# Per-token scales sent to columns through DRAM, and three vector operations of the attention heads moved to later slots

## The chip, the cores and the metric

One core of a Trainium2 chip runs the whole program. The metric is the device time of one execution in microseconds, the lower the better. Times inside an execution are microseconds from its first instruction.

## What is computed

A two-layer bidirectional encoder is applied with the same weights to 1024 tokens (prompt) and to 512 tokens (sample). The model width is 1024 and everything is fp32. Cut to what matters here:

```python
def rms_norm(x, g): return x * rsqrt(mean(x * x, -1) + EPS) * g

def even_layer(x, ...):                     # layer 0
    proj = rms_norm(x, g_pre) @ w_in        # qa, ka, va, cq, ckv, kr, gate
    # group A: 8 heads of 64; three dilated windows (128,1), (512,4), (2048,16), with a bias
    #          -slope * distance, merged by their softmax denominators
    # group B: 8 heads of multi-head latent attention (64 + 32 rotary)
    y = concat(out_a, out_b) * silu(gate)
    return x + rms_norm(y @ w_out, g_post)

def odd_layer(x, ...):                      # layer 1
    proj = rms_norm(x, g_pre) @ w_in        # q (16 heads), k, v (4 heads), gate
    # per-head rms_norm and 2-D rotary on q and k; dense softmax attention, 4 q heads per k head
    return x + rms_norm((o * silu(gate)) @ w_out, g_post)
```

The mean over the width gives each token one factor, 1/deviation. It multiplies every projection of that token.

## The kernel before

The engines' programs are written out by hand, one after the other for each engine, with semaphores between them. Tokens stand on the free axis (T = 1536, in three chunks of 512), features on the 128 partitions. Each fp32 operand is split into a high part and the rest, and each product is three matmuls (high by high, high by low, low by high). ScalarE copies the high part, VectorE or GpSimd subtracts it for the low one. The stages are: the projection of layer 0 (`entry`), its attention and output projection (`layer`), the projection of layer 1 (`inner`), its attention and output projection (`layer` again).

**The projections.** `entry` and `inner` run over units numbered n. A unit is one feature tile of 128 by one chunk of 512 tokens: 24 matmuls into one PSUM bank. A unit of q, k or gate is scaled as it leaves PSUM, by `rstd`, which holds the tokens' factors along the free axis, the same on every partition. A unit of values has tokens on the partitions (128 tokens by all value columns), so it needs the factors as columns, `rtok[128, 12]`: column i has the factors of token tile i. They are made by `token_scales` (line 475 in `entry`, line 1114 in `inner`): 12 matmuls that each turn 128 factors of one row of `rstd` into one column of a PSUM bank, which VectorE then copies to `rtok` (lines 807 and 1402). In `entry` TensorE does this after unit 11, far ahead of the values. In `inner` it does it after unit v0 - 1 = 33, directly before the values (line 1142). There the last two sums of squares for the per-head norm stand in front of it (`head_sums`, line 1112), and the copy on VectorE stands in front of the `finish` and `low` steps of the last keys. After these steps in turn ScalarE and GpSimd split the value weights (lines 1188 and 1010).

SyncE issues all DMAs from one queue, in the order of its program: for each unit n the load of the weights that are needed two tiles later, then the store of a finished unit. It waits for that store's data.

**The attention.** A head is 10 slots s = 0 to 9 (slots are counted from 0 here). In a slot TensorE computes scores for 128 keys (`scores`), the products of probabilities and values of three slots earlier (`pv`), and two or three units of the next head's maxima (`max_unit`, lines 1852 and 1856). The units go alternately to two PSUM banks SM; each waits until VectorE has reduced the unit two before it. From slot 4 on there are two units a slot. VectorE's work in a slot is in the loop after `first.main.vector`:

```python
            if s == 4 and h > 0:
                normalise(h - 1, 1)          # divide the prompt outputs of head h - 1
            if s == 4 and h + 1 < NH:
                augment(h + 1, 0)            # -max of the next head's samples, as extra rows of Q
            if g > 0 and (g - 1) % NS in SLOW_LO:
                low(g - 1)                   # low part of the probabilities of slots 4 and 8
            if s in (GATE_SLOT, GATE_LOW) and h + 2 < NA:
                bias(h + 2, s // GATE_LOW)   # GATE_SLOT = 5, GATE_LOW = 9
```

Then come, in slots 3 and 5, the high part of the probabilities (`CAST`, line 2297), and the maxima (`maximum`, line 2177 for dilated heads, 2186 for others). `bias(h + 2, half)` (line 2153) computes half of a 128 x 1280 table `Bhi` for the dilated head after next. It is there for h = 0 to 5. `augment(h + 1, 0)` (line 2198) is there for every head but the last of a layer; `scores` of head h + 1 waits for it at its slot 0. In heads 8 to 14 of both layers slot 5 also has `gate` (line 2225) and slot 9 `low_part` (line 2231), for the output projection.

## Time and profile before

| | |
|---|---|
| median of 3 runs | 2092.11 us (2091.8 to 2093.96) |
| the profiled execution | 2093.32 us, of it the span 2091.5 us |
| TensorE busy | 2035.7 us (97% of the span) |
| VectorE, ScalarE, GpSimd busy | 1214.3, 1124.2, 942.8 us |
| granted TensorE clock, mean | 0.992 of full speed |
| moved by DMA | 261 MB, 125 GB/s |

The span is the time from the first to the last instruction of the profiled execution. The difference to its own time, 1.8 us, is start and end. A matmul's start stands for when the array takes it up; the ends are modelled. A granted clock of 1.00 is 2.4 GHz, of 0.50 it is 1.2 GHz. A unit of a projection takes some 5.4 us, a slot some 2.9 us.

### The profile page before, as it was taken

Reading aid. Unit: us, or ns where it says so; the run is one execution under the profiler, and the core shown is the slowest. Engines: PE = TensorE matmul, PEld = TensorE weight load, DVE = VectorE, ACT = ScalarE, POOL = GpSimd, SP = SyncE. Lnnn points to the kernel's source line nnn. Section 1 sums busy time; section 2 is a strip of 40 time slices with the busy share of each in tenths; the row PEclk is TensorE's granted clock in tenths of the full one; section 3 lists DMA queues with packets and bytes.
Section 4 is the critical chain, followed back from the end, with each engine's and each line's share of the span. In section 5 each row is a group of like instructions: output and inputs, shape, how many; then the busy total and the mean of one; then the engine's idle time right before and its main releaser. Section 6 shows DMA issues by size and latency. Waiting matters only on the chain.

```text
span 2091.5 us, 25195 instructions
## 1 busy us (share of the span) xinstructions
PE 2035.7 (97%) x9334; PEld 1628.9 (78%) x9334; DVE 1214.3 (58%) x1922; ACT 1124.2 (54%) x1422; POOL 942.8 (45%) x479
## 2 busy tenths in 40 slices
PE   8999998999999999999999999999999999999997
PEld 6878886888888877777887667888777777777885
DVE  5332135335666666663559778424477777776454
ACT  6142234435566667665446444243577777778431
POOL 1222224434545555555102566423576666667401
PEclk9999999999999999999999999999999999999999
DMA  5133469627655754734335223263233343332534
GB/s 193 42 126 123 157 237 334 163 69 152 126 111 113 174 116 91 159 79 154 121 116 183 101 101 116 86 184 100 73 74 81 75 120 72 78 78 88 171 110 152
DMA packets 167898, 261.34 MB, mean 125 GB/s; under 512 B 75536, under 2 KB 84368, under 8 KB 167776
## 3 DMA queue, kind: packets, MB, share of 16 engines
q1 hardware_dynamic: 167776, 259.73, 43.6%
q8 instruction: 74, 1.21, 0.2%
q14 instruction: 48, 0.39, 0.1%
HBM read 161.77 MB, written 97.91 MB: 124 GB/s over the span
## 4 chain that ended last, share of the span: by engine, by line
PE 88%; DVE 5%; ACT 3%; issue 2%; POOL 2%; DMA 1%; SPq 0%; DVEq 0%; ACTq 0%; POOLq 0%
PE SA L1930 11%; PE OP L1976 9%; PE SM L2029 5%; PE SA L534 5%; PE OP L534 5%; PE SM L1856 5%; PE OP L1983 5%; PE SA L2029 5%; PE SA L1078 4%; PE OP L1078 4%; PE OS L534 3%; PE OS L1078 2%; PE OS L2029 2%; PE OS L1976 2%; PE MT L1078 1%
## 5 line engine op out<-in xcount | busy, mean ns | idle before, releaser
L2386 POOL TENSOR_TENSOR c_PL<-c_PF,c_PH 128x1024 fp32r<-128x1024 f32 x128 | 307.3, 2407 | 142.5 <-ACT c_PH L2106 72.5
L2386 POOL TENSOR_TENSOR ab_PL<-ab_PF,ab_PH 128x1024 fp32r<-128x1024 f32 (+3 forms) x128 | 264.2, 2067 | 195.1 <-ACT ab_PH L2106 130.5
L2103 ACT ACTIVATE ab_PF<-SA 128x1024 f32<-128x1024 f32 (+3 forms) x160 | 143.6, 898 | 164.0 <-PE SA L1891 90.7
L2103 ACT ACTIVATE c_PF<-SA 128x1024 f32<-128x1024 f32 x160 | 164.5, 1028 | 89.2 <-PE SA L1930 88.8
L2186 DVE TENSOR_REDUCE c_MH<-SM 128x1 f32<-128x512 f32 x256 | 171.1, 686 | 69.7 <-PE SM L1856 69.1
L421 POOL TENSOR_TENSOR e_wl<-e_raw,e_wh 128x1024 fp32r<-128x1024 f32 (+1 forms) x31 | 73.0, 2354 | 197.2 <-ACT e_wh L603 197.2
L2106 ACT ACTIVATE c_PH<-c_PF 128x1024 fp32r<-128x1024 f32 x128 | 135.8, 1061 | 4.1
L1930 PE MATMUL SA<-c_Q,c_KA 128*128 128x512 f32 x320 | 127.9, 400 | 3.3 <-ACT c_PF L2103 3.3
L1856 PE MATMUL SM<-c_KA,c_Q 128*128 128x512 f32 x320 | 126.2, 396 | 2.4 <-DVE c_MH L2186 2.4
L1930 PE MATMUL SA<-c_Q,c_KB 72*128 72x512 f32 x320 | 127.0, 397 | 0.0
L2177 DVE CUSTOM_DVE_ANT_0 ab_BS<-SM,ab_Bhi 128x512 f32<-128x512 f32 (+1 forms) x192 | 86.0, 465 | 70.0 <-PE SM L1852 69.6
L1010 POOL TENSOR_TENSOR n_wl<-n_raw,n_wh 128x1024 fp32r<-128x1024 f32 (+1 forms) x24 | 53.1, 2214 | 156.8 <-ACT n_wh L1188 156.8
L2106 ACT ACTIVATE ab_PH<-ab_PF 128x1024 fp32r<-128x1024 f32 (+3 forms) x128 | 119.7, 935 | 4.1
L2186 DVE TENSOR_REDUCE ab_MH<-SM 128x1 f32<-128x512 f32 x128 | 85.5, 686 | 49.1 <-PE SM L1856 47.5
L1930 PE MATMUL SA<-ab_Q,ab_KA 96*128 96x512 f32 x320 | 101.4, 398 | 0.1
L1976 PE MATMUL OP<-c_PH,c_VL 128*64 128x512 f32 x256 | 101.3, 396 | 0.0
L1976 PE MATMUL OP<-c_PH,c_VH 128*128 128x512 f32 x256 | 101.1, 395 | 0.0
L1976 PE MATMUL OP<-ab_PH,ab_VH 128*128 128x512 f32 (+2 forms) x256 | 92.6, 362 | 0.0
L1976 PE MATMUL OP<-ab_PH,ab_VL 128*64 128x512 f32 (+2 forms) x256 | 85.8, 356 | 0.0
L1856 PEld LDWEIGHTS SM<-c_KA,c_Q 128*128 128x128 f32 x320 | 60.1, 188 | 29.8 <-DVE c_MH L2186 7.9
L1983 PE MATMUL OP<-c_PL,c_VH 128*128 128x512 f32 x256 | 80.0, 394 | 0.0
L1930 PEld LDWEIGHTS SA<-c_Q,c_KA 128*128 128x128 f32 x320 | 60.5, 189 | 20.3 <-ACT c_PF L2103 5.4
(513 smaller groups left out, 5867.5 us busy)
## 6 DMA issues: line engine op xcount, KB each, us to landing
c_Q<-qC_hi SPq DMA_DIRECT2D x32, 384.0 KB, 5.2
e_raw<-in_w_tiles SPq DMA_DIRECT2D x20, 512.0 KB, 4.1
n_raw<-in_w_tiles SPq DMA_DIRECT2D x20, 512.0 KB, 3.8
e_XF<-in_xT SPq DMA_DIRECT2D x12, 512.0 KB, 10.3
silu_gate<-e_ta SPq DMA_DIRECT2D x24, 256.0 KB, 2.1
ab_Q<-qA_hi SPq DMA_DIRECT2D x16, 384.0 KB, 5.5
ab_G<-silu_gate SPq DMA_DIRECT2D x24, 256.0 KB, 3.9
ab_res<-in_xT SPq DMA_DIRECT2D x24, 256.0 KB, 2.9
```

The costliest lines, as they stand in the source:

```text
L534: mm = nc.tensor.matmul(out, a[b][:, ks], x[:, k, cols(c)], start=(k + i == 0), stop=(k == KT - 1 and i == 2))
L1078: mm = nc.tensor.matmul(out, a[b][:, ks], x[c][k][:], start=(k + i == 0), stop=(k == KT - 1 and i == 2))
L1856: nc.tensor.matmul(SM[:, x * CH:(x + 1) * CH], Q1[h % 3][0:n, q0:q0 + P], keys(h)[0][0:n, k0:k0 + CH], start=True, stop=True).then_inc(m_r ...
L1930: mm = nc.tensor.matmul(out, w, y, start=(i == 0), stop=(i == len(mms) - 1))
L1976: nc.tensor.matmul(out[0:r], w[:, kt, :], PH[p][:, pc], start=(st and i == 0), stop=False, skip_group_check=h < NA)
L1983: mm = nc.tensor.matmul(out, vh[:, kt, :], PL[p][:, pc], start=False, stop=(en or h < NA), skip_group_check=h < NA)
L2029: mm = nc.tensor.matmul(bank_of(n, last), w[t][:, ks], y, start=(k + i == 0), stop=(k == KT - 1 and i == 2))
L2103: nc.scalar.activation(used(PF[p], h, s), used(SA, h, s), ACT.Exp).then_inc(e_done, 1)
L2106: nc.scalar.activation(used(PH[p], h, s), used(PF[p], h, s), ACT.Copy).then_inc(p_hi[0], 1)
L2177: nc.vector.tensor_tensor_reduce(out=BS[:, x * CH:x * CH + n], in0=SM[:, x * CH:x * CH + n], in1=table.bitcast(F32), scale=1.0, scalar=-3. ...
L2186: nc.vector.reduce_max(dst, src, axis=AX_X).then_inc(m_done, 1)
L2386: nc.gpsimd.tensor_tensor(used(PL[p], h, s), used(PF[p], h, s), used(PH[p], h, s).bitcast(F32), ALU.subtract).then_inc(p_lo[0], 1)
```

## The change

1. `token_scales` is gone from both projections, with the VectorE copies and TensorE's waits. Instead SyncE writes row 0 of `rstd` (1536 numbers) to DRAM and reads it back turned into columns of `rtok`. In `entry` the write stands before the load of unit 12, and four reads (2 x 128 x 4 and 2 x 128 x 2 elements) stand before the load of unit 16. In `inner` the write stands at the end of unit 10 and one read (128 x 12 elements) at the end of unit 12, ahead of 83 semaphore clears.
2. `bias(h + 2, 0)` and `bias(h + 2, 1)` move from the front of slots 5 and 9 to the ends of slots 7 and 8 (counted from 1: of the 8th and the 9th).
3. `augment(h + 1, 0)` moves from slot 4 to the end of slot 7, ahead of the bias half.

```diff
         sp.dma_start(sin[:], A["sinB"]).then_inc(tab_in, 16)
         for n in range(N):
+            if n == 12:
+                sp.wait_ge(rstd_ready, NC)
+                sp.dma_start(S["tok0"], rstd[0:1, :]).then_inc(tok_ready, 16)
+            if n == 16:
+                sp.wait_ge(tok_ready, 16)
+                for t0, count, i in ((0, 4, 0), (SEQ, 2, 8)):
+                    for side in range(2):
+                        src = S["tok0"][:, t0:t0 + 256 * count].rearrange("o (m p s) -> s (o p) m", p=P, s=2)[side]
+                        sp.dma_start(rtok[:, i + side * count:i + (side + 1) * count], src,
+                                     allow_slow_non_contiguous=True).then_inc(tok_done, 16)
             for w in begins[n]:
...
         def latent_square_sum(j):
             c, q = STAT[j]
-            if j == 0:
-                pe.wait_ge(tok_done, 1)
             if q == 0:
...
                 pe.wait_ge(l_sq, 3 * c + 3)
             square_sum(NC + j, sq[q][:])
-
-        def token_scales():
-
-            pe.wait_ge(rstd_ready, NC)
-            pe.wait_ge(deviation, NC)
-            for i in range(TT):
-                mm = nc.tensor.matmul(sums[NC % 2][:, i:i + 1], rstd[0:1, token_tile(i)], ones[0:1, 0:1],
-                                      start=True, stop=True)
-            mm.then_inc(tok_ready, 1)
 
...
             if n in (6, 8):
                 x_square_sum(n // 2 - 2)
-            if n == 11:
-                token_scales()
             if 0 <= n - STAT0 - 1 < 12 and (n - STAT0) % 2 == 1:
...
                 act.wait_ge(mm_done, n + 1)
                 if kind[n] == "value":
-                    act.wait_ge(tok_done, 1)
+                    act.wait_ge(tok_done, 64)
                 scale = rtok[:, U[n][2]:U[n][2] + 1] if kind[n] == "value" else scale_b if kind[n] == "qB" else 1.0
...
                 dve.wait_ge(hi_done, i + 1)
                 if name == "value":
-                    dve.wait_ge(tok_done, 1)
+                    dve.wait_ge(tok_done, 64)
                 scale = rtok[:, c:c + 1] if name == "value" else scale_b if name == "qB" else 1.0
...
             if n - LAG in ropes:
                 low(n - LAG)
-            if n == 12:
-                dve.wait_ge(tok_ready, 1)
-                nc.vector.tensor_copy(rtok[:], sums[NC % 2][:, 0:TT]).then_inc(tok_done, 1)
             j = (n - STAT0) // 2
...
             if n - 1 in gates:
                 store_gate(gates.index(n - 1))
+            if n == 10:
+                sp.wait_ge(rstd_ready, NC)
+                sp.dma_start(S["tok1"], rstd[0:1, :]).then_inc(tok_ready, 16)
             if n == 12:
+                sp.wait_ge(tok_ready, 16)
+                sp.dma_start(rtok[:], S["tok1"].rearrange("o (i p) -> (o p) i", p=P),
+                             allow_slow_non_contiguous=True).then_inc(tok_done, 16)
                 before.y_stored(sp)
...
             nc.tensor.matmul(sums[i % 2], sel[:], tsq[i % 2][:], start=True, stop=True).then_inc(q_sum, 1)
 
-        def token_scales():
-
-            pe.wait_ge(rstd_ready, NC)
-            pe.wait_ge(acc_read, v0 - 1)
-            for i in range(TT):
-                mm = nc.tensor.matmul(bank(v0 + 4)[:, i:i + 1], rstd[0:1, i * P:(i + 1) * P], ones[0:1, 0:1],
-                                      start=True, stop=True)
-            mm.then_inc(tok_ready, 1)
-
         def values(n0):
...
                     if q == 0 and i % 2 == 0:
                         pe.wait_ge(acc_read, n0 + i // 2 - 5)
-                    if q == 0 and i == 8:
-                        pe.wait_ge(tok_done, 1)
                     c, tok = token_tile(i)
...
                         n, (n - 3 + n // CATCH,) if n > 8 else ()):
                     head_sums(m)
-            if n == v0 - 1:
-                token_scales()
             if n >= gate0:
...
                 return
             act.wait_ge(mm_done, n + 1)
-            act.wait_ge(tok_done, 1)
+            act.wait_ge(tok_done, 16)
             for i in range(2):
...
         c = U[n][2]
         if kind[n] == "value":
-            dve.wait_ge(tok_done, 1)
+            dve.wait_ge(tok_done, 16)
             dve.wait_ge(hi_done, len(qk) + 2 * (n - v0) + 2)
...
                 for k in range(1, KT)[3 * (n - 1):3 * n]:
                     add_square(dve, 2, k)
-            if n == v0 - 1:
-                dve.wait_ge(tok_ready, 1)
-                nc.vector.tensor_copy(rtok[:], bank(v0 + 4)[:, 0:TT]).then_inc(tok_done, 1)
             if n - 1 in qk and n != v0:
...
             if s == 4 and h > 0:
                 normalise(h - 1, 1)
-            if s == 4 and h + 1 < NH:
-                augment(h + 1, 0)
             if g > 0 and (g - 1) % NS in SLOW_LO:
                 low(g - 1)
-            if s in (GATE_SLOT, GATE_LOW) and h + 2 < NA:
-                bias(h + 2, s // GATE_LOW)
             if s == GATE_SLOT and gate_of(h) is not None:
...
             for u in units[some:]:
                 maximum(h + 1, u)
+            if s == 7 and h + 1 < NH:
+                augment(h + 1, 0)
+            if s in (7, 8) and h + 2 < NA:
+                bias(h + 2, s - 7)
             if s == 2 and h + 1 < NA:
...
     S = {"O": scratch("att_out", [32 * HD, T]),
          "X1": scratch("x_mid", [D, T]),
+         "tok0": scratch("token_scale0", [1, T]), "tok1": scratch("token_scale1", [1, T]),
          "gate0": scratch("silu_gate0", [D, T]), "gate1": scratch("silu_gate1", [D, T])}
```

VectorE in slots 4 and 5 of dilated head 1 (`ab_Q` is written by `augment`, `ab_Bhi_211` from `ab_BD` by `bias`, `ab_BF` by the low bias, `ISA ab_BS,ab_MH` is a maximum of 512 or fewer columns with its small read-out row), before:

```order
L2204 TENSOR_TENSOR ab_Q_99<-MT,ab_negsel 8x512
L2177 ISA ab_BS,ab_MH<-SM,ab_Bhi_213 128x512
L2177 ISA ab_MH 128x1
L2164 SCALAR_TENSOR_TENSOR ab_BF<-ab_BD,ab_slope,ab_BL 128x384
L2177 ISA ab_BS,ab_MH<-SM,ab_Bhi_213 128x192
L2177 ISA ab_MH 128x1
L2214 TENSOR_TENSOR ab_PL_117<-ab_PF_109,ab_PH_113 128x704
L2158 SCALAR_TENSOR_TENSOR ab_Bhi_211<-ab_BD,ab_slope,ab_BL 128x640
L2297 CAST ab_PH_114<-ab_PF_110 128x672
```

and changed:

```order
L2161 ISA ab_BS,ab_MH<-SM,ab_Bhi_213 128x512
L2161 ISA ab_MH 128x1
L2148 SCALAR_TENSOR_TENSOR ab_BF<-ab_BD,ab_slope,ab_BL 128x384
L2161 ISA ab_BS,ab_MH<-SM,ab_Bhi_213 128x192
L2161 ISA ab_MH 128x1
L2198 TENSOR_TENSOR ab_PL_117<-ab_PF_109,ab_PH_113 128x704
L2277 CAST ab_PH_114<-ab_PF_110 128x672
```

The first and the last but one of the nine rows are gone from here.

VectorE from the last maximum of slot 7 to the first of slot 9 of the same head, before:

```order
L2177 ISA ab_BS,ab_MH<-SM,ab_Bhi_213 128x192
L2177 ISA ab_MH 128x1
L2177 ISA ab_BS,ab_MH<-SM,ab_Bhi_213 128x512
L2177 ISA ab_MH 128x1
L2177 ISA ab_BS,ab_MH<-SM,ab_Bhi_213 128x192
L2177 ISA ab_MH 128x1
L2214 TENSOR_TENSOR ab_PL_117<-ab_PF_109,ab_PH_113 128x704
L2158 SCALAR_TENSOR_TENSOR ab_Bhi_211<-ab_BD,ab_slope,ab_BL 128x640
L2177 ISA ab_BS,ab_MH<-SM,ab_Bhi_213 128x512
```

and changed:

```order
L2161 ISA ab_BS,ab_MH<-SM,ab_Bhi_213 128x192
L2161 ISA ab_MH 128x1
L2188 TENSOR_TENSOR ab_Q_99<-MT,ab_negsel 8x512
L2142 SCALAR_TENSOR_TENSOR ab_Bhi_211<-ab_BD,ab_slope,ab_BL 128x640
L2161 ISA ab_BS,ab_MH<-SM,ab_Bhi_213 128x512
L2161 ISA ab_MH 128x1
L2161 ISA ab_BS,ab_MH<-SM,ab_Bhi_213 128x192
L2161 ISA ab_MH 128x1
L2142 SCALAR_TENSOR_TENSOR ab_Bhi_211<-ab_BD,ab_slope,ab_BL 128x640
L2198 TENSOR_TENSOR ab_PL_117<-ab_PF_109,ab_PH_113 128x704
L2161 ISA ab_BS,ab_MH<-SM,ab_Bhi_213 128x512
```

`augment` and the first bias half now stand between slots 7 and 8. The second half has changed places with the low part of slot 8.

TensorE in `inner` at the turn from keys to values (`n_tsq` by `n_headsel` are the head sums), before:

```order
L1078 MATMUL MT<-n_XH_239,n_wl_270 128x512
L1112 MATMUL SM<-n_tsq_290,n_headsel 128x512
L1112 MATMUL SM<-n_tsq_289,n_headsel 128x512
L1119 MATMUL OS<-ones,n_rstd 128x1 x12
L1142 MATMUL SA<-n_wh_267,n_XH_216 128x256
```

and changed:

```order
L1078 MATMUL MT<-n_XH_239,n_wl_270 128x512
L1112 MATMUL SM<-n_tsq_290,n_headsel 128x512
L1112 MATMUL SM<-n_tsq_289,n_headsel 128x512
L1131 MATMUL SA<-n_wh_267,n_XH_216 128x256
L1131 MATMUL SA<-n_wh_267,n_XL_240 128x256
```

The twelve one-column products are gone; the first product of the values follows the head sums.

## Rows read from the trace of the kernel before

**Rows 1.** The page: busy time, share of the span and instructions of each engine.

```profile
PE 2035.7 (97%) x9334; PEld 1628.9 (78%) x9334; DVE 1214.3 (58%) x1922; ACT 1124.2 (54%) x1422; POOL 942.8 (45%) x479
```

**Rows 2.** Waits of TensorE: who waited for whom, us in total, times, longest.

```profile
PE SM L1852 <- DVE ab_MH L2177: 4.1, 6, 0.8
PE SA L534 <- POOL e_wl L421: 3.5, 1, 3.5
...
PE SM L1856 <- DVE c_MH L2186: 2.4, 7, 0.3
```

**Rows 3.** Timeline of TensorE in `entry` after unit 11: start, duration, instruction.

```profile
81.56 2.98 PE L480 MATMUL SM<-ones,e_rstd 1*128 1x1 f32 x24
84.47 0.50 PE L534 MATMUL SA<-e_XH,e_wh 128*128 128x512 f32 x1
```

**Rows 4.** Five stretches: length, busy of PE, PEld, DVE, ACT, POOL; PEclk, DMA, GB/s.

```profile
84.00:91.00 7.00, 7.00 (x27) 5.65 (x27) 0.00 (x0) 0.00 (x0) 3.68 (x3) 0.76 0.01 2
1158.00:1166.00 8.00, 5.95 (x18) 4.34 (x18) 5.17 (x6) 4.31 (x7) 5.78 (x4) 0.79 0.01 2
1188.00:1196.00 8.00, 6.52 (x28) 4.99 (x27) 6.62 (x7) 2.47 (x4) 5.18 (x3) 1.00 0.44 156
1243.00:1251.00 8.00, 6.04 (x18) 4.13 (x17) 6.08 (x7) 5.14 (x8) 5.47 (x4) 0.79 0.37 128
1337.50:1343.00 5.50, 5.50 (x30) 5.48 (x31) 3.54 (x5) 1.15 (x2) 2.54 (x3) 0.60 0.28 96
```

**Rows 5.** Timeline of TensorE in `inner`, from the head sums to the values.

```profile
1332.60 1.12 PE L1112 MATMUL SM<-n_tsq,n_headsel 128*128 128x512 f32 x2 [1.96 <-ACT n_tsq L1236]
1333.65 3.96 PE L1119 MATMUL OS<-ones,n_rstd 1*128 1x1 f32 x24
1337.54 0.58 PE L1142 MATMUL SA<-n_wh,n_XH 128*128 128x256 f32 x1
```

**Rows 6.** Timeline of GpSimd, and a stretch of the values at full clock.

```profile
1341.34 1.28 POOL L1010 TENSOR_TENSOR n_wl<-n_raw,n_wh 128x512 fp32r<-128x512 f32 x1 [2.59 <-ACT n_wh L1188]
```

```profile
1343.00:1348.00 5.00, 5.00 (x44) 5.00 (x43) 0.00 (x0) 0.00 (x0) 0.00 (x0) 1.00 0.32 104
```

**Rows 7.** Timeline of VectorE, dilated head 1, slots 4 and 5.

```profile
522.31 0.68 DVE L2204 TENSOR_TENSOR ab_Q<-MT,ab_negsel 8x512 fp32r<-8x512 f32 x1
...
524.45 1.71 DVE L2214 TENSOR_TENSOR ab_PL<-ab_PF,ab_PH 128x704 fp32r<-128x704 f32 x1
526.08 0.87 DVE L2158 SCALAR_TENSOR_TENSOR ab_Bhi<-ab_BD,ab_slope,ab_BL 128x640 fp32r<-128x640 f32 x1
...
527.29 0.68 DVE L2177 CUSTOM_DVE_ANT_0 ab_BS<-SM,ab_Bhi 128x512 f32<-128x512 f32 x1
```

**Rows 8.** Timeline of TensorE at the same slot 5.

```profile
528.03 0.50 PE L1852 MATMUL SM<-ab_KA,ab_Q 128*128 128x512 f32 x1 [0.78 <-DVE ab_MH L2177]
```

**Rows 9.** Timeline of the same head: GpSimd in slot 7, VectorE's maxima of slots 7 and 8.

```profile
531.88 1.71 POOL L2386 TENSOR_TENSOR ab_PL<-ab_PF,ab_PH 128x704 fp32r<-128x704 f32 x1 [1.20 <-ACT ab_PH L2106]
```

```profile
531.12 0.69 DVE L2177 CUSTOM_DVE_ANT_0 ab_BS<-SM,ab_Bhi 128x512 f32<-128x512 f32 x1 [1.03 <-PE SM L1852]
...
533.66 0.69 DVE L2177 CUSTOM_DVE_ANT_0 ab_BS<-SM,ab_Bhi 128x512 f32<-128x512 f32 x1 [1.56 <-PE SM L1852]
```

**Rows 10.** Timeline of a head of layer 1: VectorE in slot 8, TensorE in slot 5.

```profile
1882.07 1.38 DVE L2186 TENSOR_REDUCE c_MH<-SM 128x1 f32<-128x512 f32 x2 [1.40 <-PE SM L1856]
```

```profile
1875.94 0.50 PE L1856 MATMUL SM<-c_KA,c_Q 128*128 128x512 f32 x1 [0.34 <-DVE c_MH L2186]
```

**Rows 11.** DMA issues: tensors, count, KB each, median us from issue to landing.

```profile
n_raw<-in_w_tiles SPq DMA_DIRECT2D x20, 512.0 KB, 3.8
...
c_VH<-vC_hi SPq DMA_DIRECT2D x4, 384.0 KB, 4.4
```

**Rows 12.** Timeline in `inner`: SyncE's store in unit 12, ScalarE's split of the load behind it.

```profile
1206.99 0.43 SPq L963 DMA_DIRECT2D qC_lo<-n_sl  x1
```

```profile
1225.89 1.05 ACT L1188 ACTIVATE n_wh<-n_raw 128x1024 fp32r<-128x1024 f32 x1
```

## The prediction

> **What bounds the kernel now.** I read the busy times first: TensorE works for 97% of the span [rows 1]. So only two things can pay: work taken off TensorE, and an idle moment of TensorE that ends earlier. I then read the waits of TensorE. Two of them belong to VectorE's reduction of the maxima: 4.1 us in six waits in the dilated heads, 2.4 us in seven in layer 1 [rows 2]. The timelines came next. They show where TensorE runs the products that the change takes out [rows 3, 5] and where it waits for VectorE [rows 8, 10]. Last I read the granted clock around these places [rows 4], since a stretch at half clock costs time that no wait shows.
>
> **Part 1: the token scales in the first projection.** The twelve products are 24 passes, and TensorE spends 84.47 - 81.56 = 2.9 us on them [rows 3]. They stand alone in its order and nothing waits in front of or behind them, so all of the 2.9 us goes. Behind them the clock falls: over the 7 us from 84 to 91 the granted clock averages 0.76 with TensorE busy throughout [rows 4]. It is at one of two levels, 2.4 or 1.2 GHz, so 0.24 x 7 = 1.7 us were lost. What TensorE did before the fall were these one-column products. Without them it runs full products all through, so I take the 1.7 us as gained too. Bounds for that term: 0 and 1.7. Sum 4.6.
>
> What comes in their place is SyncE's. The factors are needed by the values, eight feature tiles later. The write costs a queue entry. The reads move 1536 single elements; the nearest row is a load of 384 KB in 1536 runs of 256 bytes, which lands after 4.4 us [rows 11]. I take 4.4 us, between about 2 us (if bytes count) and several times 4.4. Nothing on TensorE's path waits for any of it here.
>
> **Part 2: the token scales in the second projection.** TensorE starts them at 1333.65 and the values at 1337.54, so 3.9 us of its time go [rows 5]. The clock is halved again: 0.60 over the 5.5 us from 1337.5, which cost 0.4 x 5.5 = 2.2 us of the values [rows 4]. Here not all of it goes, because TensorE also stands idle for 1.96 us before the head sums [rows 5], and that idle time stays. The same idle time stands near 1158 and 1243. Behind both the granted clock averages 0.79 over 8 us, which is 1.7 us lost; behind a shorter idle time, of 1.5 us, near 1188 it stays at 1.00 [rows 4]. So I expect a half-clock stretch of 1.7 us cost to stay and count 2.2 - 1.7 = 0.5, with 0 and 2.2 as ends. Sum 4.4.
>
> Does another wait take its place? The values' second quarter needs a weight that GpSimd has split at 1341.34 + 1.28 = 1342.6 [rows 6]. The values would now begin at 1333.7. A quarter is 72 matmuls, and 44 take 5 us [rows 6], so it ends 8.2 us later, at 1341.9. That would be a wait of 0.7 us at most, but the removed copy held VectorE up ahead of the steps that release this split, and a half-clock stretch delays TensorE as well. I count 0.
>
> The read of the columns enters SyncE's queue behind the store at 1206.99 [rows 12], ahead of the load of a weight tile. That tile lands 3.8 us after its issue [rows 11] and is split at 1225.89 [rows 12]. The slack is 1225.9 - 3.8 - 1207.4 = 14.7 us, against the 4.4 of the read. Cost 0.
>
> **Part 3: the dilated heads.** In slot 5 TensorE waits 0.78 us for a maximum [rows 8]. VectorE is late because slot 4 holds `augment` (0.68 us), then the low part (1.71 us), and slot 5 begins with the bias half (0.87 us) ahead of the cast and the maximum at 527.29 [rows 7]. Without the two moved ones VectorE is up to 1.5 us earlier, about twice the wait. The low part itself can't begin before its input, but the bias half alone (0.87) covers the 0.78. Heads 1 to 5 have both the bias and the division in slot 4, which is 5 x 0.78 = 3.9 us; they are most of the 4.1 of [rows 2].
>
> At their new place, before the maximum at 533.66, VectorE was idle for 1.56 us [rows 9], and the two moved operations need 0.68 + 0.87 = 1.55. But GpSimd runs from 531.88 to 533.59 [rows 9], and VectorE's operations on two SBUF tensors seem to wait for it: the low part of 704 columns took 1.71 us at 524.45 [rows 7], where GpSimd had started on the low bias just before. So the bias half may end at 533.59 + 0.87 = 534.5, 0.8 us late. These slots follow one another after 533.66 - 531.12 = 2.5 us [rows 9]; the reduction takes 0.69 of it and starts some 0.5 after its matmul, so 1.3 us of delay are free before TensorE, which writes this bank again a slot later, has to wait. I count nothing. The second half only changes places with the low part of slot 8. That is needed three slots later.
>
> **Part 4: layer 1.** Heads 8 to 14 show seven waits of 0.34 in slot 5 [rows 2, 10], with `augment` in slot 4, as long as in the dilated heads (0.68 us) [rows 7]. At the end of slot 7 VectorE is idle for 1.40 us [rows 10], so it fits. Gain 7 x 0.34 = 2.4 us. The scores that need it come two slots later. In layer 0 the latent heads show no such wait, so moving `augment` there gives nothing.
>
> **Sum.** 2.9 + 1.7 + 3.9 + 0.5 + 3.9 + 2.4 = 15.3 us. The profiled execution took 2093.3, so 2078.0 against it; the median of the runs is 1.2 lower, which gives **2076.8 us**.
>
> **A rule that speaks against this change.** The single elements are priced above by a row with as many runs. The Trainium skill (DMA: Bandwidth & Descriptors, Rules for kernel authors) advises against turning data by a plain DMA with a rearranged access pattern and names a 19-fold difference to the hardware transpose. If that factor stood on the 4.4 us, an estimate from that page would be 84 us for the read, and the sum would turn to 2076.8 + 84 - 14.7 = 2146. No row of this trace has a run of 4 bytes.
>
> **The rivals.**
> 1. VectorE is late anyway, now at the ends of slots 7 and 8. For it speaks GpSimd's operation at 531.88 [rows 9]: if the bias half has to wait for the whole of it, 0.68 + 1.71 + 0.87 = 3.3 us stand where 1.56 were free, 1.7 us late where 1.3 cost nothing, and a new wait of some 0.4 us appears in each of six heads, 2.4 us. With none of the 6.3 of parts 3 and 4 gained that gives 2076.8 + 6.3 + 2.4 = 2085.5. Against it: the idle times in rows 9 and 10.
> 2. The time off TensorE comes back as a wait for split weights: TensorE already waits 3.5 us for one at the end of the first projection [rows 2], which could eat 3.5 of part 1, and 0.7 of part 2 (above). If both happen: 2081.0. Against it: the chain to that weight itself starts from TensorE's progress.
> 3. Slower: the read of single elements in `inner` holds the DMA queues so long that the weight tile behind it comes late. It decides from 14.7 us on, 3.3 times the 4.4 of rows 11, and it outweighs the gain of 15.3 from 30 us on. At 40 us: 2076.8 + 40 - 14.7 = 2102.1. For it: tiny runs, no row that prices them.
> 4. No difference: the same read takes 26 to 34 us, or parts 1 and 2 only uncover the clock's fall elsewhere.
>
> **How the numbers follow.** The forecast has 0.68, rival 1 has 0.14, rival 2 has 0.08, rival 3 has 0.05, rival 4 has 0.05. Some 0.2% (4.2 us) is what a measurement of this kernel can tell from no change. The first three are faster by more than that: 0.90. Same 0.05, slower 0.05. The range: downward, no half-clock stretch behind the idle time in `inner` (1.7 less) and one stretch less elsewhere by chance (1.7 less) give 2073.4, so 2073.5. Upward it takes in rivals 1 and 2 up to 2085.5, so 2086.
>
> **What would show it.** Right: no one-column products; at the turn to the values 0 to 1 us between head sums and values; no 0.78 us waits in the dilated heads and no 0.34 us ones in layer 1; clock 1.00 behind unit 11 of `entry`. Wrong: new waits of TensorE on `ab_MH` in slots 8 or 9, a read of `rtok` that lands after more than 14.7 us, a wait for `n_wl` of over 1 us behind the 13th unit.

## The result

The changed kernel takes **2072.97 us** (median of 4 runs, 2071.03 to 2074.5), the kernel before 2092.32 (4 runs, 2091.8 to 2093.96). The ratio is 0.9906, with a 95% interval of 0.9889 to 0.9923. The gain is 19.35 us, where 15.3 were forecast; 2072.97 lies just below the range, which began at 2073.5. The profiled execution took 2073.06 with a span of 2071.3.

### The profile page after: what moved, and what is told of

Read it like the earlier page. It is cut to its first block, busy times and chain, and to the rows that moved or that the text cites. A ratio compares the mean times of both kernels' runs of the same rounds, so it can differ in the third digit from the quotient of the medians.

```text
span 2071.3 us, 25101 instructions
## 1 busy us (share of the span) xinstructions
PE 2019.8 (98%) x9286; PEld 1618.1 (78%) x9286; DVE 1222.9 (59%) x1920; ACT 1124.4 (54%) x1422; POOL 945.3 (46%) x479
## 4 chain that ended last, share of the span: by engine, by line
PE 89%; ACT 3%; DVE 3%; POOL 2%; issue 1%; DMA 1%; DVEq 0%; SPq 0%; ACTq 0%; POOLq 0%
PE SA L1914 13%; PE OP L1960 10%; PE SM L1840 5%; PE SM L2013 5%; PE SA L533 5%; PE OP L1967 5%; PE OP L533 5%; PE SA L2013 5%; PE OP L1078 4%; PE SA L1078 3%; PE OS L533 3%; PE OS L1960 3%; PE OS L1078 2%; PE OS L2013 2%; PE SM L1836 2%
## 5 line engine op out<-in xcount | busy, mean ns | idle before, releaser
L1039 POOL TENSOR_TENSOR n_ta<-n_ta,n_table 128x512 f32<-128x512 f32 x30 | 43.1, 1437 | 74.2 <-ACT n_tsq L1223 65.5
## 6 DMA issues: line engine op xcount, KB each, us to landing
e_XF<-in_xT SPq DMA_DIRECT2D x12, 512.0 KB, 10.6
```

## The profile after

The busy times of the page, after, against [rows 1]. TensorE has 48 instructions and 16 us less, VectorE 9 us more with two instructions less.

```profile
PE 2019.8 (98%) x9286; PEld 1618.1 (78%) x9286; DVE 1222.9 (59%) x1920; ACT 1124.4 (54%) x1422; POOL 945.3 (46%) x479
```

The waits of TensorE, after, against [rows 2]. Both waits for the maxima, of `ab_MH` and `c_MH`, are gone from the list. `e_wl` stands as it was, at 3.5.

```profile
PE SM L1112 <- ACT n_tsq L1223: 6.0, 3, 2.0
PE OP L1078 <- POOL n_wl L1010: 3.7, 2, 2.6
PE SA L533 <- POOL e_wl L431: 3.5, 1, 3.5
PE SA L1914 <- ACT c_PF L2087: 3.3, 6, 0.7
```

Three stretches of the changed kernel (columns as in [rows 4]): behind unit 11 of `entry`, behind the idle time near 1235, and from the turn to the values on. In the first and the third the clock was lost before; now it stands at 1.00.

```profile
80.80:87.80 7.00, 7.00 (x33) 5.79 (x32) 2.34 (x5) 1.26 (x2) 4.88 (x3) 1.00 0.00 0
1233.00:1241.00 8.00, 6.04 (x17) 3.82 (x16) 6.08 (x7) 5.14 (x8) 5.26 (x3) 0.79 0.37 124
1323.30:1331.30 8.00, 8.00 (x65) 7.72 (x64) 7.79 (x8) 3.56 (x6) 7.23 (x5) 1.00 0.19 73
```

The turn in the timeline of TensorE, against [rows 5]. The same 1.96 us of idle time stand ahead of the two head sums, and the values follow at once.

```profile
1322.81 1.12 PE L1112 MATMUL SM<-n_tsq,n_headsel 128*128 128x512 f32 x2 [1.96 <-ACT n_tsq L1223]
1323.37 0.68 PE L1131 MATMUL SA<-n_wh,n_XH 128*128 128x256 f32 x1
```

Dilated head 1 on VectorE, against [rows 7, 9]: the ends of slots 7 and 8 with the maxima between them, and GpSimd's operation of the same time. The two moved operations stand behind one another, the bias half takes 1.42 us instead of 0.87, and the maximum of the next slot follows without idle time.

```profile
524.94 0.68 DVE L2188 TENSOR_TENSOR ab_Q<-MT,ab_negsel 8x512 fp32r<-8x512 f32 x1
525.65 1.42 DVE L2142 SCALAR_TENSOR_TENSOR ab_Bhi<-ab_BD,ab_slope,ab_BL 128x640 fp32r<-128x640 f32 x1
527.00 0.68 DVE L2161 CUSTOM_DVE_ANT_0 ab_BS<-SM,ab_Bhi 128x512 f32<-128x512 f32 x1
...
527.88 0.87 DVE L2142 SCALAR_TENSOR_TENSOR ab_Bhi<-ab_BD,ab_slope,ab_BL 128x640 fp32r<-128x640 f32 x1
528.68 0.88 DVE L2198 TENSOR_TENSOR ab_PL<-ab_PF,ab_PH 128x704 fp32r<-128x704 f32 x1
529.49 0.68 DVE L2161 CUSTOM_DVE_ANT_0 ab_BS<-SM,ab_Bhi 128x512 f32<-128x512 f32 x1
```

```profile
524.69 1.71 POOL L2370 TENSOR_TENSOR ab_PL<-ab_PF,ab_PH 128x704 fp32r<-128x704 f32 x1 [1.00 <-ACT ab_PH L2090]
```

The reads of the columns among the DMA issues (columns as in [rows 11]).

```profile
e_rtok<-token_scale SPq DMA_DIRECT2D x2, 2.0 KB, 2.2
e_rtok<-token_scale SPq DMA_DIRECT2D x2, 1.0 KB, 2.1
n_rtok<-token_scale SPq DMA_DIRECT2D x1, 6.0 KB, 2.9
```

**Where the time went.** I matched each instruction of TensorE in one trace with the same one in the other, and subtracted the starts. This difference is called the lag; it falls where a kernel gains on the one before. The changed kernel gains in four places; of the rest of its -20.27, +1.7 stands early in `inner` and -1.3 outside the columns, most of that between 320 and 500. The table gives the change of the lag over each stretch of the kernel before, for the changed kernel and for the six kernels of experiments 1 to 6. Each row is one profiled execution of its kernel.

| difference to before, us | entry, 81 to 92 | dilated heads, 500 to 673 | turn of `inner`, 1329 to 1344 | heads of layer 1, 1720 to 1906 | early `inner`, 1150 to 1256 | all |
|---|---|---|---|---|---|---|
| the change | -4.75 | -5.52 | -6.02 | -4.33 | +1.67 | -20.27 |
| tokens alone | -4.76 | -0.47 | -6.02 | 0 | -1.50 | -11.94 |
| attention alone | 0 | -5.48 | +1.57 | -4.33 | -0.23 | -10.15 |
| bias halves alone | +1.52 | -4.25 | 0 | 0 | +1.25 | -2.58 |
| augment alone | +1.50 | -3.36 | +1.57 | -4.33 | +0.28 | -2.41 |
| tokens of entry alone | -4.75 | -0.67 | 0 | 0 | +1.47 | -4.28 |
| tokens of inner alone | -0.04 | -0.73 | -6.00 | 0 | +0.17 | -7.44 |

The three rows without a change of the dilated heads still show -0.5 to -0.7 there, so that much belongs to the execution of before that was profiled, and the heads' own part is about 5.0. The entries of +1.5 and +1.57 in the columns of `entry` and of the turn are half-clock stretches that are 3.4 us longer. Of the 1.2 us between 320 and 500, 0.35 are the sixth, shorter wait of [rows 2]; the rest differs by as much among kernels with the same attention (the whole part is -0.1 to -1.3 in the changed kernel and experiments 2, 7 and 8).

The early part of `inner` follows from where the clock falls. In all 13 profiles that keep the order of the head sums there is one half-clock stretch at an idle time of TensorE between 1150 and 1190. Where it comes at the first one, ahead of the head sums near 1160 (7 profiles, the kernel before among them), TensorE then waits 1.4 to 1.5 us for `n_wl`. Where it doesn't (6, the changed kernel among them), TensorE comes sooner, waits 2.6 to 2.7 us, and the stretch stands behind this wait. So the sooner stretch costs next to nothing and the later one some 1.5 us, though both last 3.4 us. A further 1.6 us is gained where no stretch stands behind the idle time near 1243. The two together give the entries of this column within 0.4 us. The wait before, the wait after, and the changed kernel's clock around it (columns as in [rows 4], where the row at 1158 has the clock before):

```profile
1189.74 0.50 PE L1078 MATMUL OP<-n_XH,n_wh 128*128 128x512 f32 x1 [1.48 <-POOL n_wl L1010]
```

```profile
1178.37 0.80 PE L1078 MATMUL OP<-n_XH,n_wh 128*128 128x512 f32 x1 [2.64 <-POOL n_wl L1010]
```

```profile
1176.00:1184.00 8.00, 5.63 (x18) 4.57 (x19) 7.70 (x10) 2.23 (x4) 5.69 (x3) 0.79 0.49 174
```

The executions of one kernel differ in the same way: augment alone took from 2082.95 us at a mean clock of 0.993 to 2090.91 at 0.990, and the latter is the one in the table, 6.3 us above its median.

## The experiments

**1 and 2. The change in two halves.** The first leaves the attention as it was before, the second the token scales.

```diff
+            if s == 4 and h + 1 < NH:
+                augment(h + 1, 0)
...
+            if s in (GATE_SLOT, GATE_LOW) and h + 2 < NA:
+                bias(h + 2, s // GATE_LOW)
...
-            if s == 7 and h + 1 < NH:
-                augment(h + 1, 0)
-            if s in (7, 8) and h + 2 < NA:
-                bias(h + 2, s - 7)
```

> Both projections as in the change, the attention loop as before. Theory A (the four parts add, and a wait of TensorE costs more than its idle time shows): the tokens' part is 4.5 us in the first projection and about 5.9 in the second, some 10 us below before, 2082. Theory B (the sizes of the prediction: the attention moves give 6.3): the tokens' part must then hold the rest of the measured 19.4 us, 13 us, 2079. In this profile the waits of 0.78 and 0.34 us in the heads must stand as before.

> Projections as before, both moves in the attention. Theory A: 5 to 6 us in the dilated heads and 4.3 in layer 1, some 10 us below before, 2082. Theory B: 3.9 + 2.4 = 6.3 us, 2086.

Measured: tokens alone 2083.4 us (2080.96 to 2083.96), ratio 0.9952 [0.994, 0.9965]; attention alone 2083.41 (2082.11 to 2084.37), 0.9956 [0.9943, 0.9968]. Against the 2092.3 beside them each half brings 8.9 us. I had 9.0 for the tokens and 6.3 for the attention. By the times the forecast's shortfall is all in the attention; the traces show one in the second projection as well (the table's third column). Tokens alone lies nearer to theory A than to B; attention alone lies between the two (2082 and 2086), and for it the trace decides, with 5.48 and 4.33 us in the heads. The two halves add up to 17.8 of the 19.4 us by their medians and to 22.1 of 20.3 in the traces; both differences are of the size that the clock moves from one execution to the next.

**3 and 4. The attention's two moves, each alone.**

```diff
-            if s in (GATE_SLOT, GATE_LOW) and h + 2 < NA:
-                bias(h + 2, s // GATE_LOW)
...
+            if s in (7, 8) and h + 2 < NA:
+                bias(h + 2, s - 7)
```

```diff
-            if s == 4 and h + 1 < NH:
-                augment(h + 1, 0)
...
+            if s == 7 and h + 1 < NH:
+                augment(h + 1, 0)
```

> Only the two bias halves move; augment stays in slot 4. Theory A: the bias half alone (0.87 us) covers the idle 0.78 but not the whole loss of a head of about 1.0, so some 4 to 5 us in the dilated heads, nothing in layer 1, 2087 to 2088. Theory B: exactly 3.9 us, 2088.4, and the same 0.34 us waits in layer 1.

> Only augment moves (0.68 us out of slot 4); the bias halves stay. Theory A: 7 x 0.61 = 4.3 us in layer 1, and in the dilated heads a wait of 0.1 to 0.3 us is left, 3 to 5 us gained there: 7 to 9 us in all, 2083.5 to 2085.5. Theory B: 2.4 us in layer 1 and 5 x 0.68 = 3.4 in the dilated heads: 5.8 us, 2086.5.

Measured: bias halves alone 2089.83 (2086.15 to 2091.87, 11 runs), 0.9986 [0.9977, 0.9994]; augment alone 2084.66 (2082.95 to 2090.91), 0.9961 [0.9947, 0.9974]. Augment alone came as theory A had it, 7.7 us below before. Bias alone brings 2.5 us, less than either theory had expected (4 to 5, and 3.9); its trace has the gain in the heads, and against it half-clock stretches that cost 1.52 and 1.25 us in the projections. With augment alone the wait in the dilated heads is left at 0.2 us a head, as the waits of TensorE show, against 0.8 in [rows 2]; the waits for `c_MH` are gone.

```profile
PE SM L1852 <- DVE ab_MH L2177: 1.1, 6, 0.2
```

In the dilated heads either move alone gives most of the gain: at each of the five heads the matmul that waited starts 0.94 us sooner behind the one ahead with both moves, 0.80 with the bias halves and 0.59 with augment. That the bias half alone covers the wait was in the prediction. All of layer 1's 4.33 us come from augment.

**5 and 6. The token scales of one projection alone.** One kernel has the `entry` hunks of the diff, the other the `inner` hunks; these two lines stand for them.

```diff
-            if n == 11:
-                token_scales()
```

```diff
-            if n == v0 - 1:
-                token_scales()
```

> Only the first projection gets its columns through DRAM. The one-column products (2.9 us) and the half-clock stretch behind them (1.6 us) go: 4.5 us below before, 2087.8. Rival: the half-clock stretch had another cause and comes back elsewhere: 2.9 us, 2089.4.

> Only the second projection gets its columns through DRAM. Theory A: 3.9 us of products and nearly the whole of the 2.2 us that the half clock cost: 5.9 us, 2086.4. Theory of the prediction: a half-clock stretch stays behind the idle time of TensorE before the head sums, in every run: 4.4 us, 2087.9. The profile shows which: the granted clock behind the three idle times of 2 us (before the sums of units 5, 18 and 32).

Measured: entry 2088.66 (2087.43 to 2089.86, 11 runs), 0.9984 [0.9975, 0.9993]; inner 2085.88 (2085.04 to 2087.26, 7 runs), 0.9972 [0.9962, 0.9983]. Against the 2092.2 beside them that is 3.5 and 6.3 us. Entry's time lies midway between what was expected (2087.8) and its rival (2089.4) and does not decide. The trace does: entry's part is 4.75 us, with no half-clock stretch behind unit 11, and 1.47 are lost again early in `inner`, where the stretch came late. Inner's part is 6.0. Behind the turn no half-clock stretch is left in either kernel that has inner's part. This stretch of the inner kernel holds the idle time and the ten microseconds around it at full clock:

```profile
1326.00:1336.00 10.00, 8.04 (x47) 6.30 (x47) 7.87 (x12) 4.42 (x7) 6.07 (x5) 1.00 0.27 105
```

**7. The products put back at another place.** The changed kernel with the 24 passes behind unit 30 of `entry`, their result unused.

```diff
+            if n == 30:
+                for i in range(TT):
+                    nc.tensor.matmul(sums[NC % 2][:, i:i + 1], rstd[0:1, token_tile(i)], ones[0:1, 0:1],
+                                     start=True, stop=True)
```

> The changed kernel with the twelve one-column products put back into the first projection, behind unit 30 in a stretch where TensorE has no idle time; their result is not used. If they alone halve the clock: 2.9 us of products and 1.7 of clock, 4.6 above the changed kernel, 2077.6, with a clock of 0.50 for a few us behind them. If not: 2.9 us, 2075.9, clock 1.00 throughout.

Measured: 2076.89 (2074.64 to 2077.3), 0.9926 [0.9913, 0.9938]. The time, 3.9 us above the changed kernel, lies between the two theories (2.9 and 4.6) and does not decide. The trace does: behind the products the clock stays at 1.00, and against the changed kernel the lag grows by 3.15 us only. A half-clock stretch of 3.4 us stands at another place, behind the idle time at the turn of `inner`:

```profile
1324.00:1332.00 8.00, 8.00 (x57) 8.00 (x56) 7.79 (x8) 3.10 (x5) 6.78 (x5) 0.79 0.27 103
```

**8. The second head sum of each pair made later.** At three places of `inner` two head sums stand behind one another and TensorE waits up to 2 us for the second one's square. This kernel puts the second sum behind the first products of the next unit.

```diff
+                    if q == 0 and i == 3:
+                        head_sums(v0 - 2)
...
+                    if i == 0 and n in (9, CATCH + 1):
+                        head_sums(5 if n == 9 else n - 3)
...
-                for m in {8: (4, 5), CATCH: (n - 3, n - 2), v0 - 1: (n - 2, n - 1)}.get(
+                for m in {8: (4,), CATCH: (n - 3,), v0 - 1: (n - 2,)}.get(
```

> The changed kernel with three head sums moved behind work of the next unit: that of unit 5 behind 9 matmuls of unit 9, that of unit 18 behind 9 of unit 21, that of unit 32 behind 18 matmuls of the values. Each of the three idle times of 2 us goes, and the half clock that follows some of them. If TensorE alone bounds these places: 3 x 2.3 = 6.9 us and up to 2 x 1.7 of clock, 2063 to 2066. If the split of the weights bounds the stretch around the first two (waits for n_wl of 1 to 2.6 us there), they grow and only the third pays: 2.3 to 4 us, 2069 to 2070.7.

Measured: **2069.98** (2068.87 to 2070.69), 0.9894 [0.9879, 0.9909], 3.0 us below the changed kernel and the fastest one here. Two waits took 3.2 of the 5.9 us of idle time. The one for `n_wl` behind unit 12 grew from 2.64 to 4.70 us, and at the second quarter of the values TensorE now waits for a split weight:

```profile
1179.24 0.80 PE L1078 MATMUL OP<-n_XH,n_wh 128*128 128x512 f32 x1 [4.70 <-POOL n_wl L1010]
...
1329.71 1.13 PE L1112 MATMUL SM<-n_tsq,n_headsel 128*128 128x512 f32 x2 [1.10 <-POOL n_wl L1010]
```

The second is the wait of rival 2: GpSimd's split starts at 1328.15 and takes 1.50. In the changed kernel it ends at 1329.95 + 1.54 = 1331.5, and the quarter there at 1332.4, so 0.9 us are spare. The number is the one expected if only the third place pays, but the traces share the gain otherwise: against the changed kernel 2.9 us are won between 1150 and 1256 and only 0.8 at the turn, and 1.1 are lost between 320 and 500. That it fits is partly luck.

**9. Twelve reads instead of one.** The changed kernel, the read of the columns in `inner` issued twelve times.

```diff
+                for r in range(12):
+                    sp.dma_start(rtok[:] if r == 0 else S["spare"][:, 12 * r:12 * r + 12],
+                                 S["tok1"].rearrange("o (i p) -> (o p) i", p=P),
+                                 allow_slow_non_contiguous=True).then_inc(tok_done, 16)
...
-            act.wait_ge(tok_done, 16)
+            act.wait_ge(tok_done, 192)
```

> The changed kernel with the read of the columns in inner issued twelve times in a row, eleven of them into spare memory. It puts a price on reads of single elements and tests the slack of 14.7 us that I gave the weight load behind them. In the changed kernel one read takes 0.46 us of issue and lands after 2.9 us. Theory A (each read costs its issue on the queue, and they overlap in flight): 11 x 0.46 = 5.1 us more ahead of the weight load, inside the slack, so the same 2073 within 1 us. Theory B (the reads land one after another, the weight load waits for them): 11 x 2.9 = 32 us, 17 us more than the slack, so about 2090.

Measured: 2079.04 (2078.62 to 2081.26), 0.9935 [0.9921, 0.995], 6.1 us more than the changed kernel. Neither theory holds. The timeline of SyncE shows the one read, then the eleven, and the weight load behind them:

```profile
1198.92 0.46 SPq L989 DMA_DIRECT2D n_rtok<-token_scale  x1
1199.42 12.01 SPq L989 DMA_DIRECT2D spare<-token_scale  x11
1216.94 0.34 SPq L936 DMA_DIRECT2D n_raw<-in_w_tiles  x1
```

Eleven reads in a row cost 12.01 us of issue, 1.09 each and not 0.46. The load comes 13.3 us later than in the changed kernel, where it is issued at 1203.68; this whole place is 1.3 us later here, so 12.0 are the reads' own. TensorE waits for its low part behind the head sums. In the changed kernel, and in the one before, it waits there too, but for 1.10 us; here for 3.97:

```profile
1220.69 0.50 PE L1078 MATMUL OP<-n_XH,n_wh 128*128 128x512 f32 x1 [1.10 <-POOL n_wl L1010]
```

```profile
1224.87 0.63 PE L1080 MATMUL OP<-n_XH,n_wh 128*128 128x512 f32 x1 [3.97 <-POOL n_wl L1012]
```

Behind this wait stands a half-clock stretch of 3.4 us (1225.1 to 1228.5), which no other kernel has there. The wait grew by 2.9 us, so the slack is 12.0 - 2.9 = 9.1 us, not 14.7; and 2.9 + 1.6 for the clock + the 1.3 from before this place are 5.8 of the 6.1. The trace of before would have told: its load of that tile is issued not behind the store of [rows 12] but at 1212.57, since 83 semaphore clears lie between, and no wait is seen there. From there the slack is 1225.9 - 3.8 - 1212.6 = 9.5 us.

```profile
1206.99 0.43 SPq L963 DMA_DIRECT2D qC_lo<-n_sl  x1
1212.57 0.33 SPq L942 DMA_DIRECT2D n_raw<-in_w_tiles  x1
```

**10 to 12. Where the clock falls behind one-column products.** All three are the changed kernel with the products put in again, as in experiment 7: behind unit 11, their old place, with the two waits that stood ahead of them; behind unit 12 without a wait; and behind unit 30 twice.

```diff
+            if n == 11:
+                pe.wait_ge(rstd_ready, NC)
+                pe.wait_ge(deviation, NC)
...
+            if n == 12:
...
+            if n == 30:
+                for _ in range(2):
```

> The changed kernel with the twelve products of the scales put back behind unit 11 of entry, their old place, their result unused. Nothing else of the change is undone. Theory A (the products and the fall of the clock behind them belong together at this place): a half-clock stretch of 3.4 or 6.8 us right behind them, 2.9 + 1.7 = 4.6 us or 6.3 us more, 2077.6 or 2079.3. Theory B (they cost only their own time, the clock's fall there has another cause, that is gone with the copy to the columns or with the waits for it): no half-clock stretch, 2.9 more, 2075.9.

> As before, but the products stand behind unit 12, one unit (10 us) later, and without a wait. If products of one column pull the clock down wherever they stand, a half-clock stretch follows them here; if it is a matter of where they fall in time, it follows in some kernels and not in others, as it was absent behind unit 30. Time 2075.9 without it, 2077.6 with it.

> The products stand twice, 5.8 us in all, behind unit 30 of entry, where once (2.9 us) no fall of the clock followed. If the length of the stretch of one-column products decides, the clock falls here: 2073 + 5.8 + 1.7 = 2080.5. If only the place decides, it stays at full speed: 2078.8.

Measured: unit 11 2076.8 (2076.22 to 2077.7), 0.9924 [0.9907, 0.994]; unit 12 2075.58 and twice behind unit 30 2087.28, one execution each. The three stretches behind the products, one of each kernel:

```profile
83.30:90.30 7.00, 7.00 (x21) 5.74 (x21) 0.00 (x0) 0.00 (x0) 3.83 (x3) 0.51 0.01 2
```

```profile
92.00:112.00 20.00, 20.00 (x88) 16.22 (x87) 7.79 (x12) 6.64 (x11) 2.38 (x1) 1.00 0.39 125
```

```profile
186.00:206.00 20.00, 20.00 (x91) 17.66 (x90) 2.08 (x4) 1.47 (x2) 2.39 (x1) 0.74 0.24 80
```

At unit 11 the clock is at half for 6.8 us, and against the changed kernel the lag grows by 6.3 us, which is 2.9 + 3.4. The time grew by 3.8 only, since this execution has its half-clock stretch early in `inner` at the cheap place and none near 1243, which gives 3.1 back. At unit 12 the clock stays at full, and 3.1 us are lost.

The double set starts at 189.75, the clock falls at 191.8 for 10.2 us, and the 48 passes take 8.78 us where two times 2.98 were due:

```profile
189.75 8.78 PE L591 MATMUL SM<-ones,e_rstd 1*128 1x1 f32 x48
```

```profile
189.75:191.75 2.00, 2.00 (x18) 2.00 (x18) 1.09 (x2) 0.63 (x1) 0.00 (x0) 1.00 0.47 176
191.85:198.50 6.65, 6.65 (x33) 6.64 (x32) 0.20 (x1) 0.00 (x0) 0.00 (x0) 0.50 0.23 80
```

The fall comes after the 18th pass, before even the first set of 24 was through. In experiment 7 all 24 ran at full clock at this same place. So the double length did not bring the clock down, and the place does not settle it either. The lag grows by 10.6 us here. The execution as a whole took 14.3 us more than the changed kernel, where I had given 7.5 and 5.8; 3.9 of the rest stand between 500 and 673, where TensorE was idle for 3.0 us once and ran at half clock for 3.4 us behind it (from 516.0), and 1.2 between 320 and 500. It is one execution.

## Why the prediction was off, point by point

**Part 1, tokens of entry: right.** 4.6 forecast, 4.75 in the trace. The clock's term belongs to the products: in all six profiles that have them behind unit 11 the clock falls there, in none of the eight others. It falls while the last of them run or up to 1.3 us behind them. The cause is still only half known, since it did not fall behind unit 12, and behind unit 30 it fell in one of two profiles.

**Part 2, tokens of inner: the clock's term was mis-sized.** The prediction said "I expect a half-clock stretch of 1.7 us cost to stay and count 2.2 - 1.7 = 0.5". Measured: the 3.9 of the products and 2.1 of the clock, 6.0 in all; the stretch did not stay. Of the 3.9 some 1.0 was the clock's as well: 24 such passes take 2.98 at full speed [rows 3], and here the clock fell at 1335.1, while they ran. I had read it from two other idle times of this length [rows 4]. Over the profiles with the idle time and without the products behind it the clock fell there in 1 of 8 (experiment 7). With the products it fell in 5 of 5, each time 0.5 to 1.7 us after the first of them had begun. Near 1243, the same idle time of 1.96 us is followed by a half-clock stretch in 9 of 13. What sets this apart stays open; each kernel was profiled once, so it may differ from one execution to the next. The forecast should have weighed both ends, and the full 2.2 was the one that came.

**Part 3, dilated heads: the mechanism was right, the price of a wait too low.** "5 x 0.78 = 3.9" measured about 5.0, that is 1.0 a head. At the wait of [rows 8] TensorE took 1.36 us from the start ahead (527.00) to the second one behind (528.36), and 0.36 at the same place after (520.82 to 521.18). **Part 4: the same error, larger.** "7 x 0.34 = 2.4" measured 4.33, that is 0.62 a head. The idle time in brackets is counted from the modelled end of the matmul ahead, and that end lies behind the start of the next one that could have been. This is TensorE ahead of [rows 10], in the kernel before:

```profile
1874.97 0.39 PE L1976 MATMUL OP<-c_PH,c_VH 128*128 128x512 f32 x1
1875.20 0.40 PE L1976 MATMUL OP<-c_PH,c_VL 128*64 128x512 f32 x1
...
1876.28 0.64 PE L1983 MATMUL OP<-c_PL,c_VH 128*128 128x512 f32 x2
```

and the same place after:

```profile
1856.15 0.40 PE L1960 MATMUL OP<-c_PH,c_VL 128*64 128x512 f32 x1
1856.39 0.39 PE L1840 MATMUL SM<-c_KA,c_Q 128*128 128x512 f32 x1
1856.62 0.62 PE L1967 MATMUL OP<-c_PL,c_VH 128*128 128x512 f32 x2
```

Before, the starts are 1875.20, 1875.94 and 1876.28; after, 1856.15, 1856.39 and 1856.62. Start to start the two steps take 1.08 us instead of 0.47, so the wait cost 0.61, though the row shows 0.34. Each matmul lasts 0.40 but the next starts 0.23 behind it; 0.17 of every wait is hidden in this overlap, and about 0.1 is lost on the first step behind it. Read in this way, the sums of parts 3 and 4 would have been 5.0 and 4.3, which with the other terms gives 15.3 + 1.1 + 1.9 = 18.3. With the clock's 1.6 of part 2 it is 19.9, against 19.35 measured. The range had the same gap: its lower end took in two clock stretches, 3.4 us, and nothing for the price of a wait, where 3.0 us were missing.

**The side conditions.** VectorE's bias half was held up beside GpSimd, though for a part only: it took 1.42 us, not 0.87, and ended at 527.07, where GpSimd's operation ended at 526.40. It is so at the same place of all five heads (1.41 to 1.42), while the second half, beside no operation of GpSimd, takes 0.87 or 0.88. The maximum behind it comes at 527.00, 0.5 us later than the beat of 2.56 us from 523.93 would have it, inside the 1.3 us that the prediction had free. Rival 1 did not come. The read landed after 2.9 us, below the 4.4 taken, and cost nothing; rival 3 has no footing here, but its threshold was wrong, 9.1 us and not 14.7, as experiment 9 shows. The sign that I had named, a wait for `n_wl` of over 1 us behind the 13th unit, is there with 2.64 us. It was a poor sign: the kernel before has 1.48 us at this place, where a half-clock stretch at 1161 had already made TensorE late. The kernel with the bias halves alone, which touches no token scale, has 2.6 as well. Here the weight comes at GpSimd's time, and the wait takes up what the clock gives.

**The price of single elements.** The read of 1536 single elements landed after 2.9 us, and no wait came from it. The estimate of 84 us, worked out from the rule of the Trainium skill (DMA: Bandwidth & Descriptors, Rules for kernel authors) against turning data by a rearranged access pattern, does not hold for a read of this size. The 19-fold difference itself, to the hardware transpose, is not tested: no run here has that transpose.

## What to carry to other kernels

Price a wait of TensorE start to start, from the last matmul ahead to the second one behind, against the same steps where nothing waits; the idle time shown is a lower bound (0.34 shown, 0.62 paid; 0.78 shown, 1.0 paid), and it matters most where short waits are many. A few numbers that must lie across partitions can go through DRAM, if what needs them is some microseconds away; but count the slack of what stands behind the read from its own issue in the trace, not from the instruction ahead. Take what the clock may give back behind an idle time as a range of its own, since the same idle time was followed by a fall in some of the profiles and not in others. And ask what stands behind a half-clock stretch: ahead of a wait for another engine it costs next to nothing (early `inner`), elsewhere half its length.

## What the hardware showed that I had not expected

- A read of single elements costs little alone and more in a row: 0.46 us of issue for one (1536 elements, landed after 2.9 us), 1.09 us each for eleven in a row.
- While or just after 24 one-column products ran, the clock fell from 2.4 to 1.2 GHz in six of six profiles at unit 11 and in five of five at the turn of `inner`, not in one at unit 12, and in one of two at unit 30, there after only 18 of them.
- A half-clock stretch of 3.4 us costs about 1.6 us where TensorE is the limit and next to nothing ahead of a wait for GpSimd's split (2.64 us of waiting shrink to 1.48). Stretches at one place or another are most of the difference between kernels where no edit touches them (the early part of `inner` in the table: -1.50 to +1.67).
- VectorE's operation on two SBUF tensors takes 1.42 us instead of 0.87 (128x640, 0.7 us of it beside an operation of GpSimd), and 1.71 instead of 0.88 (128x704, 1.0 us beside one).
